# A fused transformer step on one core: modulation pairs interleaved, position biases of three tiles in two transfers each, output weights split by two engines

## The diff under test

- Modulation: the pairs' products go to two other banks, so two pairs can be under way; their products and columns stand between blocks of the first chunks in a fixed order; the table's rows are made after the second tile's transposes instead of after the last one; ScalarE computes the modulated high part itself from `x`, and VectorE modulates and subtracts one block at a time.
- Biases: the twelve maps of tile 0, of tile 1 and of the decode tile come in two transfers for each tile, into buffers of their own. Tile 0's are issued during the projection (block 18), tile 1's at the start of attention, the decode tile's once step 59 has its scores. The ring of four stays for tiles 2 to 7.
- Output weights: the blocks are loaded, split and multiplied in the order 4, 5, 6, 7, 3, 0, 1, 2. GpSimd makes four low parts (slots 68 to 71), VectorE the other four (slots 73 and 74). The high part of the first tile is made in slot 71 and its low part in slot 72, ahead of the end of the slots.

```diff
-SPLIT_SLOT = 69
+W_ORDER = (4, 5, 6, 7, 3, 0, 1, 2)
+W_HIGH = {67: (4,), 68: (5,), 69: (6,), 70: (7,), 72: (3, 0), 73: (1, 2)}
+W_LOW_POOL = {68: 4, 69: 5, 70: 6, 71: 7}
+W_LOW_DVE = {73: (3, 0), 74: (1, 2)}
...
+                if b == 18:
+                    sp.wait_ge(r_stored, 16)
+                    sp.wait_ge(chunk_done, 3 * 17)
+                    for p0, c0, c1 in bias_pieces(0):
+                        src = bass.AP(tensor=r_dram.tensor, offset=p0 + c0, ap=[[1, 64], [NREL, 12], [1, c1 - c0]])
+                        sp.dma_start(e_first[p0:p0 + 64, :, c0:c1], src).then_inc(ld_first, 16)
...
+                if e < 27:
+                    sp.wait_ge(biased, biased_by(12 + 4 * (e % 4) + 3))
+                if e >= 28:
                     sp.wait_ge(biased, biased_by(e - 4))
...
-            load_e(0)
-            load_e(1)
             load_q(0, 7, 8)
             load_tile(0)
-            load_e(2)
-            load_e(3)
+            for p0, c0, c1 in bias_pieces(1):
+                src = bass.AP(tensor=r_dram.tensor, offset=p0 + c0, ap=[[1, 64], [NREL, 12], [1, c1 - c0]])
+                sp.dma_start(e_second[p0:p0 + 64, 0:12, c0:c1], src).then_inc(ld_second, 16)
+            load_tile(1)
             t_wait_freed(sp, ("gates",))
             sp.dma_start(g_dram, gaterow[:, :]).then_inc(g_stored, 16)
-            load_tile(1)
...
+            load_e(27)
+            load_tile(2)
+            for e in range(24, 12 * (NT - 1)):
+                if e != 27:
+                    load_e(e)
                 t, j = divmod(e, 12)
-                if j == 4 and 1 <= t < NT - 1:
+                if j == 4:
                     load_tile(t + 1)
-                if t == NT - 1 and j >= 4:
-                    k = j - 4
-                    if k == 0:
-                        sp.wait_ge(pv_done, 8 * (NT - 1))
-                        sp.wait_ge(keep_ready, rank_count(NT - 1, 1))
-                    sp.dma_start(owraw[:, k, :], I["w_out"][128 * k:128 * k + 128, :]).then_inc(ld_wout[k], 16)
+                if j == 8 and t == 2:
+                    load_decode_values()
+            sp.wait_ge(qk_done, 2 * (NSTEPS - 12))
+            for p0, c0, c1 in bias_pieces(NT - 1):
+                src = bass.AP(tensor=r_dram.tensor, offset=64 + p0 + c0, ap=[[1, 64], [NREL, 12], [1, c1 - c0]])
+                sp.dma_start(e_last[p0:p0 + 64, :, c0:c1], src).then_inc(ld_first, 16)
+            sp.wait_ge(keep_ready, rank_count(NT - 1, 1))
+            for k in W_ORDER:
+                if k == 0:
+                    sp.wait_ge(pv_done, 8 * (NT - 1))
+                sp.dma_start(owraw[:, k, :], I["w_out"][128 * k:128 * k + 128, :]).then_inc(ld_wout[k], 16)
...
-                k = slot - SPLIT_SLOT
-                if 0 <= k < KB:
-                    pool.wait_ge(ow_hi, k + 1)
+                if slot in W_LOW_POOL:
+                    k = W_LOW_POOL[slot]
+                    pool.wait_ge(ow_hi, W_ORDER.index(k) + 1)
                     pool.tensor_tensor(owel[:, k, :], owraw[:, k, :], oweh[:, k, :].bitcast(F32), ALU.subtract
-                                       ).then_inc(ow_lo, 1)
...
             def high_x(k):
-                act.wait_ge(x_modulated, k + 1)
-                nc.scalar.activation(hTh[:, k, :], xT[:, k, :], ACT.Copy).then_inc(x_hi, 1)
+                act.wait_ge(vchain, 5 * (k // 2) + 3)
+                for g, rows in enumerate((slice(0, SEQ), slice(SEQ, TOK))):
+                    last = nc.scalar.activation(hTh[:, k, rows], xT[:, k, rows], ACT.Identity,
+                                                scale=scaleA[:, 0, k, g:g + 1], bias=modT[:, k, g:g + 1])
+                last.then_inc(x_hi, 1)
+            def pair_row(i):
+                act.wait_ge(ada_used, i + 1)
+                if i >= 2:
+                    act.wait_ge(ada_cols, i - 1)
+                nc.scalar.activation(ada_pair[:, i % 2, :], T[i % 2][:, 0:ADA_W], ACT.Copy).then_inc(ada_out, 1)
...
             split_w(0)
+            split_w(1)
             for i in range(len(ADA_PAIRS)):
-                row_out(2 * i)
-                row_out(2 * i + 1)
-                if i == 0:
-                    for j in range(3):
-                        act.wait_ge(r_made, j + 1)
-                        nc.scalar.activation(rrow[:, 384 * j:384 * j + 384], r_bank(j), ACT.Copy).then_inc(r_out, 1)
-                    split_w(1)
+                pair_row(2 * i)
+                pair_row(2 * i + 1)
                 high_x(2 * i)
                 high_x(2 * i + 1)
...
             def split_out(k):
                 act.wait_ge(ld_wout[k], 16)
+                if k in (4, 5):
+                    act.wait_ge(qk_done, 2 * (NSTEPS - 8))
+                elif k in (6, 7):
+                    act.wait_ge(pv_done, NSTEPS - 8)
+                else:
+                    act.wait_ge(biased, 2 * NSTEPS)
                 act_copy(oweh[:, k, :], owraw[:, k, :]).then_inc(ow_hi, 1)
...
+                if slot == NSTEPS - 1:
+                    high_out(0)
+                for k in W_HIGH.get(slot, ()):
+                    split_out(k)
...
                 for kk in (k, k + 1):
+                    if kk:
+                        dve.wait_ge(x_lo, kk)
                     for g, rows in enumerate((slice(0, SEQ), slice(SEQ, TOK))):
-                        last = nc.vector.tensor_scalar(xT[:, kk, rows], xT[:, kk, rows], scaleA[:, 0, kk, g:g + 1],
+                        last = nc.vector.tensor_scalar(xmod[:, rows], xT[:, kk, rows], scaleA[:, 0, kk, g:g + 1],
                                                        modT[:, kk, g:g + 1], ALU.mult, ALU.add)
-                    last.then_inc(x_modulated, 1)
-                for kk in (k, k + 1):
+                    link(last)
                     dve.wait_ge(x_hi, kk + 1)
-                    nc.vector.tensor_tensor(hTl[:, kk, :], xT[:, kk, :], hTh[:, kk, :].bitcast(F32), ALU.subtract
+                    nc.vector.tensor_tensor(hTl[:, kk, :], xmod[:, :], hTh[:, kk, :].bitcast(F32), ALU.subtract
                                             ).then_inc(x_lo, 1)
...
-                dve.wait_ge(ld_e[e % 4], 32 * (e // 4 + 1))
-                if s == 0:
-                    dve.wait_ge(corner_ready, 1)
+                if t == 0:
+                    dve.wait_ge(ld_first, 32)
+                elif t == 1:
+                    dve.wait_ge(ld_second, 32)
+                elif t == NT - 1:
+                    dve.wait_ge(ld_first, 64)
+                else:
+                    dve.wait_ge(ld_e[e % 4], 32 * (e // 4 - 5))
+                if s % 8 == 0 and t < 2:
+                    dve.wait_ge(corner_ready, t + 1)
                 if m == 0 and s >= 4:
                     for key in prob_groups(s - 4)[-2:]:
                         t_wait_full(dve, key)
-                rev = ering[0:r, e % 4, n - 1::-1] if n == 1024 else ering[0:r, e % 4, 0:n][:, ::-1]
+                if t == 0:
+                    rev = e_first[:, e, ::-1]
+                elif t == 1:
+                    rev = e_second[:, e - 12, ::-1]
+                elif t == NT - 1:
+                    rev = e_last[0:r, e - 12 * t, ::-1]
+                else:
+                    rev = ering[0:r, 1024 * (e % 4):1024 * (e % 4) + n][:, ::-1]
                 nc.vector.tensor_tensor_reduce(out=probs(s, m)[0:r, 0:n], in0=S[m][0:r, 0:n], in1=rev,
                                                scale=-1.0, scalar=3.0e38, op0=ALU.add, op1=ALU.min,
                                                accum_out=nmax[0:r, s % 4, m:m + 1]).then_inc(biased, 1)
...
+                if slot == NSTEPS:
+                    low_out(0)
+                for k in W_LOW_DVE.get(slot, ()):
+                    dve.wait_ge(ow_hi, W_ORDER.index(k) + 1)
+                    nc.vector.tensor_tensor(owel[:, k, :], owraw[:, k, :], oweh[:, k, :].bitcast(F32), ALU.subtract
+                                            ).then_inc(ow_lo_v, 1)
...
+            def pair_products(i):
+                for part, j in enumerate(ADA_PAIRS[i]):
+                    pe.wait_ge(ld_ada[j], 16)
+                    for k in range(KB):
+                        q = 32 * (k % 4)
+                        last = pe.matmul(T[part][q:q + 32, 0:ADA_W], csil[:, k, :], ada_first[j][:, k, :],
+                                         start=(k < 4), stop=(k >= 4))
+                    last.then_inc(ada_used, 1)
+            def pair_columns(i):
+                if i:
+                    pe.wait_ge(vchain, 5 * i - 3)
+                for part, j in enumerate(ADA_PAIRS[i]):
+                    pe.wait_ge(ada_out, 2 * i + part + 1)
+                    for m in range(ADA_W // 128):
+                        nb = ADA_W // 128 * j + m
+                        last = pe.matmul(S[0][:, 256 + 2 * nb:258 + 2 * nb], ada_pair[:, part, 128 * m:128 * m + 128],
+                                         pick[:, :], start=True, stop=True)
+                    last.then_inc(ada_cols, 1)
...
```

(141 more changed lines are left out.)

15 lines of the change are left out of this document (3 added, 12 removed).

## The program it belongs to

```python
mod = silu(c) @ w_ada + b_ada                  # (1024) @ (1024, 6144), two groups
sh1, sc1, ga1, sh2, sc2, ga2 = split(mod, 6)
h = rms_norm(x, g_pre_mix) * (1 + sc1) + sh1   # modulation
z = h @ w_in                                   # 1024 x 2628: queries, keys, values, indexer
# 4 differential heads: softmax(q1 k1 + bias) - lam * softmax(q2 k2 + bias), times v, rms_norm
# 8 sparse heads: an indexer keeps the 256 best keys of a query, softmax(q k + bias) over them
# bias[q, k] = table[bucket(k - q), head], keys visible up to the query's chunk of 64
m = concat(heads) @ w_out                      # 1024 x 1024
x = x + ga1 * rms_norm(m, g_post_mix)
h = rms_norm(x, g_pre_ffn) * (1 + sc2) + sh2
x = x + ga2 * rms_norm((silu(h @ w_g) * (h @ w_u)) @ w_down, g_post_ffn)
```

## The kernel as it stood

| window | what runs | PE busy | DVE busy | POOL busy | granted clock |
|---|---|---|---|---|---|
| 28.00:48.00 | modulation, pairs 0 and 1 | 14.39 | 7.16 | 4.32 | 0.55 |
| 48.00:79.00 | pairs 2 and 3, first chunks | 28.98 | 15.41 | 0.00 | 0.91 |
| 384.00:404.00 | attention, tile 0 | 7.91 | 7.28 | 0.96 | 0.52 |
| 404.00:424.00 | attention, tile 1 | 17.89 | 14.19 | 3.00 | 0.62 |
| 444.00:658.00 | attention, tiles 2 to 7 | 202.63 | 177.35 | 21.33 | 1.00 |
| 658.00:670.00 | end of tile 7, start of the decode tile | 8.26 | 4.71 | 0.73 | 0.78 |
| 670.00:695.30 | decode tile, split of the output weights | 16.97 | 14.57 | 19.75 | 0.50 |
| 695.30:708.20 | first output products | 12.90 | 3.23 | 2.15 | 0.86 |

### One profiled run, no edit

How to read it: one execution, slowest core, us unless ns; L and a number is a source line. 1 busy time by engine, 2 the same in 40 slices (tenths; PEclk the granted TensorE clock), 3 DMA queues, 4 the chain that set the end, 5 groups by cost and what they waited for, 6 DMA issues and landing times.

```text
span 1558.2 us, 26793 instructions
## 1 busy us (share of the span) xinstructions
PE 1461.9 (94%) x9651; PEld 1256.9 (81%) x9651; DVE 975.5 (63%) x2091; ACT 647.4 (42%) x1352; POOL 430.9 (28%) x438
## 2 busy tenths in 40 slices
PE   5898999998799999969998999999999999999998
PEld 3676998997456666648878999999999998878886
DVE  3526999998699888654587555555555543362453
ACT  4256222222477767743573322333322333343432
POOL 3011111110111100051114344444344435443432
PEclk8899999999599999959999999999999999999999
DMA  9310456731455544251331222222222246656571
GB/s 294 113 48 15 125 183 190 228 99 69 120 145 161 145 137 121 67 153 68 111 112 50 84 82 82 66 57 82 82 82 82 70 132 221 198 175 244 176 258 68
DMA packets 170757, 194.70 MB, mean 125 GB/s; under 512 B 17405, under 2 KB 142910, under 8 KB 170666
## 3 DMA queue, kind: packets, MB, share of 16 engines
q1 hardware_dynamic: 170666, 193.51, 41.4%
HBM read 161.93 MB, written 31.55 MB: 124 GB/s over the span
## 4 chain that ended last, share of the span: by engine, by line
PE 84%; DVE 5%; ACT 3%; DMA 3%; issue 2%; SPq 2%; POOL 1%; POOLq 0%; DVEq 0%; ACTq 0%
PE PJ L2198 14%; PE S L2471 14%; PE S L2541 9%; PE T L2471 7%; PE PJ L2471 7%; PE S L2335 5%; PE PJ L2541 4%; PE T L2541 4%; PE S L2442 4%; PE T L2310 3%; PE PJ L2442 3%; PE PJ L2397 2%; PE PJ L2400 2%; PE S L2161 1%; DMA ering<-r_scratch 1%
## 5 line engine op out<-in xcount | busy, mean ns | idle before, releaser
L1649 DVE TENSOR_SCALAR_CACHE_REDUCE scrap<-work,cand 128x384 uint8<-128x384 f32 (+6 forms) x217 | 177.9, 884 | 1.1
L2090 DVE TENSOR_TENSOR dl<-draw,dh 128x1024 fp32r<-128x1024 f32 x66 | 82.8, 1263 | 143.9 <-ACT dh L1288 143.7
L2198 PE MATMUL PJ<-hTh,wh 128*128 128x352 f32 (+2 forms) x480 | 160.8, 335 | 0.0
L2198 PE MATMUL PJ<-hTh,wl 128*128 128x352 f32 (+2 forms) x480 | 157.9, 329 | 0.0
L2198 PE MATMUL PJ<-hTl,wh 128*128 128x352 f32 (+2 forms) x480 | 157.8, 329 | 0.0
L630 POOL TENSOR_TENSOR wab_a<-graw,wab_a 128x512 fp32r<-128x512 f32 x63 | 82.7, 1328 | 252.4 <-ACT wab_a L1288 252.4
L1288 ACT ACTIVATE dh<-draw 128x1024 fp32r<-128x1024 f32 x66 | 69.9, 1059 | 144.1 <-PE S L2541 89.3
L1029 POOL TENSOR_TENSOR wl<-wraw,wh 128x1024 fp32r<-128x1024 f32 (+1 forms) x21 | 49.5, 2357 | 285.2 <-ACT wh L1131 285.2
L1933 DVE TENSOR_TENSOR mix_later<-mix_later,S 128x256 f32<-128x256 f32 (+1 forms) x147 | 61.0, 427 | 65.3 <-PE S L2471 64.3
L1818 DVE CUSTOM_DVE_ANT_0 sc<-S,ering 128x128 f32<-128x128 f32 (+8 forms) x108 | 74.8, 724 | 42.8 <-DMA ering<-r_scratch 21.2
L1100 POOL TENSOR_TENSOR al<-araw,ah 128x384 fp32r<-128x384 f32 x44 | 72.1, 1639 | 106.0 <-ACT ah L1288 106.0
(11 more groups left out here) (319 smaller groups left out, 3505.8 us busy)
## 6 DMA issues: line engine op xcount, KB each, us to landing
draw<-in_w_down SPq DMA_DIRECT2D x66, 512.0 KB, 3.7
graw<-in_w_gu SPq DMA_DIRECT2D x44, 512.0 KB, 5.4
ada<-in_w_ada SPq DMA_DIRECT2D x16, 1024.0 KB, 7.4
h_scratch<-hid SPq DMA_DIRECT2D x22, 544.0 KB, 3.4
wraw<-in_w_in SPq DMA_DIRECT2D x20, 512.0 KB, 5.8
araw<-h_scratch SPq DMA_DIRECT2D x44, 192.0 KB, 3.8
ada_first<-in_w_ada SPq DMA_DIRECT2D x8, 1024.0 KB, 12.3
q_scratch<-qst SPq DMA_DIRECT2D x8, 544.0 KB, 2.9
```

The lines of the kernel that those rows point to most:

```text
L1649: ins = nc.vector.tensor_scalar(scrap[0:r, o:o + n], work[0:r, o:o + n], least_score, None, ALU.is_ge, ALU.add, accum_out=rows_at(count, i))
L2090: nc.vector.tensor_tensor(dl[slot][:, :], draw[slot][:, :], dh[slot][:, :].bitcast(F32), ALU.subtract).then_inc(d_lo, 1)
L2198: last = pe.matmul(chunk_bank(3 * b + c)[0:w, 0:n], wp[:, b % 2, k, 0:w], hp[:, k, c0:c0 + n], start=(k == 0 and p == 0), stop=(k == KB - ...
```

## Measured

The edit saved 1.5% of the run time.

The changed kernel takes 1535.61 us, the median of four runs (1535.06 to 1537.93), where the kernel before takes 1561.06 us. The ratio is 0.9848, with a 95% interval of 0.982 to 0.9875: 1.5% faster, 25 us. The time lies in the range that was given, the gain is 10 us short of the forecast. The profiled execution took 1535.06 us, with a span of 1533.3 us.

A forecast was written before the change was run, and what follows sets the result against it. TensorE was taken as the bound over the span, with three stretches where it waits or runs at the lower clock; 11 + 12 + 12 = 35 us off 1561 gave 1526 us, range 1514 to 1540.

The forecast's parts named there:

- the three gains: Modulation 11 us, start of attention 12, decode tile and output weights 12, each on the chain that ends last.
- Modulation, forecast 11 us: Up to the projection's first chunks: they start at about 41 us instead of 48.46; 11 us off, between 8 and 14.
- the table rows would lie under the transposes: In the modulation: 2.67 us of table rows would be covered by the transposes of x.
- Start of attention, forecast 12 us: Tiles 0 and 1: biases there beforehand remove waits for transfers; 12 us off, between 8 and 15.
- as forecast (4, and 407 to 397): Attention starts some 4 us earlier, and tile 1 begins near 397 us instead of 407.37.
- one or two more microseconds: Inside tile 1: this much more comes off after its earlier start.
- the middle of attention stays as it is: The middle of attention, like everything after the output products, only moves forward, unchanged.
- some 17 us: Bias additions' waits for transfers in tiles 0 and 1, out of 23.4 us; not all would come back.
- Batched transfers would be slow: Strongest way to a slower kernel: batches take 71 us, tile 1 waits until 457 us, total 1588 us; slower: 0.03.
- Decode tile and output weights, forecast 12 us: The 5.22 us bias wait goes and output products start without delay; 12 us for both, between 8 and 14.
- goes straight on: TensorE passes from the last value product to the output products, which began about 8 us later before.
- inside the slots: Output weights: two engines make the low parts, GpSimd's eight and tile 0's before, within the attention slots.

## Review

### Why the direction and the range were right, and the gain 10 us smaller than forecast

The kernel became 25 us faster since TensorE was kept waiting in three stretches of a chain that it otherwise fills, and each wait was shortened: the stretch up to the end of the projection by 7.5 us, the first attention tiles by 7.5 us, and the decode tile with the split of the output weights by 9.3 us. The rest of the span moved forward unchanged (from the first output products to the end 862.9 us before, 862.3 after). Of the 35 us forecast, 3.5 are missing in the modulation, 4.5 at the start of attention and 2.7 in the decode tile. The causes are work put where something else had to wait for it: table rows and ScalarE's high parts in the modulation, six loads ahead of a ring load, and GpSimd's subtractions beside a busy VectorE.

- **That the three gains lie on the path and add up: right.** With the modulation part alone the kernel took 1550.95 us against 1560.71, and its span was 9.0 us shorter. With the biases of tiles 0 and 1 back in the ring, and the old order of loads with it, it took 1541.52 us, against 1535.61 with all of the change.
- **Modulation, forecast 11 us, measured 7.5 (9.0 in the span of the kernel with it alone).** The step that failed was that the table rows would lie under the transposes, and that TensorE would then run without gaps from about 29 us on, so that the first chunks start at 41 us. The rows put between the transposes took 3.94 us and held every transpose behind them in the program, so that the last one ended at 32.6 us instead of 28.7. And ScalarE made two high parts before it copied out the second pair's row, for which TensorE stood 3.45 us. The scale that those high parts waited for took 1.29 us instead of 0.17, beside a GpSimd subtraction. The start of the first chunks, 3.1 us later than forecast, makes up nearly all of the 3.5 us; what was to come off behind it (3.5 us) came (3.4). With both orders altered the first chunks started at 40.12 us instead of 44.15, and the kernel took 1532.53 us.
- **Start of attention, forecast 12 us, measured 7.5.** The first bias addition came 4.0 us earlier than the shift behind it explains, and tile 1 came 10.0 us earlier than it explains, both as forecast (4, and 407 to 397), and the lower clock stayed there (granted 0.50 up to 389.9 us and 0.59 up to 406.5 us). That the 10.0 fits is in part luck: VectorE was 12.9 us ahead of the shift at the end of tile 0, and tile 1's queries, not TensorE and VectorE, then set the start and took 2.9 us of it back. The "one or two more microseconds" came off too, 1.8 us. Two other steps failed. That the middle of attention stays as it is put the cost of the moved loads at nothing: the six loads of the decode tile's values, taken out of the crowded start, now stand in the one queue ahead of a ring load at 427.5 us, for which VectorE waits 3.2 us in tile 2, and 4.3 us were lost there with the lower clock behind the wait (granted 0.66 from 430 to 440 us). With these loads two tiles later, and tile 1's queries ahead of its biases, the kernel took 1530.15 us, the granted clock was 1.00 in those 10 us, and the stretch from tile 1's first bias addition to step 67 of 72, in the decode tile, was 4.2 us shorter. And the "some 17 us" of waits in tiles 0 and 1 were 15.1: the 5.22 us taken off the 23.4 are the length of one transfer, while VectorE stood idle in the decode tile four times for 8.3 us. With the biases of tiles 0 and 1 in the ring again 14.8 us came back.
- **Batched transfers would be slow: it did not come as feared, but the transfers did set a start.** The rival in which a tile's maps take as long as 24 single transfers, 71 us, did not come: both transfers of tile 1 landed within 10.4 us of issue. Beside them tile 1's queries came 11.6 us after issue, and TensorE waited 3.4 us for them. Putting the queries first moved most of the wait to VectorE (2.79 us) and gave 1.0 us. From 376.5 to 389.9 us the queries, biases and values came in at 205 GB/s with the engines busy throughout.
- **Decode tile and output weights, forecast 12 us, measured 9.3.** The transfer waits went, and from step 67 to the first output products it took 29.2 us instead of 38.4. That TensorE "goes straight on" was right: the 6.6 us for which it stood idle between the last value product and the output products went to nothing. But the way from step 67 to the end of the last value product became only 2.6 us shorter (31.8 to 29.2), not 5.2. The step that failed was that the low parts would be done "inside the slots" at no cost: GpSimd's four subtractions of 2.35 us stopped VectorE for the length of each, in the middle of the softmax of the decode tile, where operations of 0.21 and 0.67 us took 2.30 and 2.75. Before, the first of them ran while VectorE waited for bias transfers, and so cost little: at 674.53 us, beside GpSimd's subtraction of 672.59, the pair of scalings took 0.88 us. With all low parts on GpSimd and late again, that way was 2.2 us shorter than with the change (27.0), but TensorE then waited 6.1 us for the output products, and the kernel took 1538.4 us. With all low parts on VectorE the stage from step 67 to the output products took 24.2 us instead of 29.2, and the kernel 1530.98 us.

The Trainium skill, on the page "SBUF — State Buffer", section "SBUF: two separate sides", says that the pair of ports that VectorE and GpSimd share is "an **exclusive lock**, not a bandwidth split": where a VectorE instruction has two SBUF inputs and the GpSimd one reads SBUF, whichever starts first keeps the pair for its whole instruction. By that rule, the trace agrees: VectorE's operation at 649.05 us, which has two such inputs, started 0.07 us behind GpSimd's at 648.98 and ended with it, at 651.35 against 651.33.

The Trainium skill, on the page "DMA: Bandwidth & Descriptors", section "Issuing engines are not separate DMA queues", says that DMAs started by different engines run on the same 16 DMA engines and interleave there. Here SyncE issued all of these loads, so no run shows the part on several issuers; that transfers under way share one set of engines agrees with the trace: the mean busy share was 1.00 from 376.5 to 389.9 us, and with the queries ahead they landed after 5.8 us instead of 11.6 while the larger bias transfer took 11.8 us instead of 10.4.

### What to carry to other kernels

When waits are taken out of a stretch, ask of each engine's order what fills the gap next: TensorE work put "under" other work delays all that stands behind it, 3.9 us here, if that work was itself waited for, and an engine that copies a row late costs as much as a late transfer. In these traces a subtraction on GpSimd was nearly free beside a VectorE that waits, and cost nearly its full length beside one that set the pace; four blocks of it were cheaper on VectorE itself (4.8 us more work there, and the stretch 4.9 us shorter). Loads that nobody needs soon want a place in the queue where the ring has time to spare: the same six cost 4.3 us in tile 2 and 1.0 us in tile 4.

### What the runs showed of the hardware that was not expected

- A VectorE operation on a 64x1 operand took 2.30 us instead of 0.21, and one on 128x4 (the scale of the first pair) 1.29 us instead of 0.16, beside a GpSimd subtraction. In the kernel before, one on 64x128 at 681.75 us took 2.41 instead of 0.27, beside GpSimd's subtraction of 681.73. In these three the length of the VectorE operation hardly mattered, only what was left of GpSimd's.
- The six table products took 0.81 to 0.84 us each between the transposes and mostly 0.48 behind them (before, where the granted clock was 0.75 in that window, one took 0.842 and the median 0.484). The longer time looks like the 1.2 GHz level, but the record of the granted clock has 1.00 for 16.8 to 20.8 us, and this was not settled.
- Some 2 us at the start differ from execution to execution with the clock: with the same modulation code the first six products of the first chunks took 1.06 us in one kernel, at a granted clock of 1.00, and 1.97 in five others, at 0.50, and the first chunks ended between 69.72 and 71.50 us. In the one, TensorE had been busy for all of 38 to 42 us at 0.50; in the others, for 0.7 to 2.1 of these 4 us.
- Tile 1's two transfers of twelve maps each, 576 and 768 KB, landed in 7.1 and 10.4 us, where one map's two, 48 and 64 KB, had taken 2.6 and 2.8 us before (medians): twelve maps in the time of about three or four single transfers.
